# Gate and up of a mixture-of-experts kernel: 64-column weight blocks held stationary on each half of the array

## The chip, the cores and the metric

One core of one Trainium2 chip. The time is the device time of one execution, in microseconds; lower is better. Three executions of the kernel before took 2014.86, 2016.68 and 2017.67 us, so the median is 2016.68 us.

## The reference, cut to what matters

A two-layer encoder trunk on 512 tokens of 1024 channels, fp32. Each layer has a mixer (layer 0: Fourier mixing beside attention; layer 1: spatial gating) and then a mixture of 64 experts of which each token takes 8, plus one shared expert. The change touches the experts only:

```python
def expert_block(args):
    toks, rw, e = args
    xb = x_pad[toks]
    hb = jax.nn.silu(xb @ w_gate[e]) * (xb @ w_up[e])
    return (hb @ w_down[e]) * rw[:, None].astype(xb.dtype)
...
routed = jax.ops.segment_sum(yb.reshape(P, D), row_tok, num_segments=T + 1)[:T]
```

`w_gate[e]` and `w_up[e]` are 1024 x 256, `w_down[e]` is 256 x 1024. The tokens come from a routing by sigmoid scores, so the number of rows per expert varies.

## The kernel before, in words

**Experts.** The kernel runs over all 64 experts of a layer in order, with up to 96 token rows each (`NB = 96`; what exceeds them goes through an overflow path afterwards). The first 8 experts and the last 4 are written out; those between run in a loop of four experts (a quad). Layer 0 and layer 1 have the same code.

**Weights.** SP loads an expert's gate, up and down weights, 1 MB each, into one of four slots of a ring in SBUF (lines 493 to 512). The load for expert n+4 waits until the down projection of expert n is done (`down_mm`), since both use the same slot.

**Tokens.** GpSimd gathers an expert's rows four experts ahead with three indirect DMAs (line 1555). VectorE turns them into `xgT`, with channels on partitions, two experts ahead (line 1312).

**TensorE, per expert** (`expert_step`, line 684): `gate_up` with the 96 tokens stationary and the weights moving. Eight steps over the 1024 channels put gate and up side by side into one PSUM bank, 96 rows by 2 x 256 columns. Then comes `down` of the expert before, four matmuls of 512 columns. Last, `turn_hidden` waits for the product of Silu(gate) and up (`h_done`) and transposes it into a second bank, as `down` needs it with the hidden channels on partitions. In each quad's first step `slot_table` also computes the next quad's tables (20 small matmuls). Every matmul goes through the helper on line 543, so its line is always L543; the transposes are L668.

**ScalarE** takes Silu of gate (line 977), scales the second half of the result of the expert before (line 969), and copies the transposed product to SBUF (line 981). **VectorE** multiplies Silu by up (line 1328), turns tokens for expert n+2, builds the quad's tables, and scales the first half of the result (line 1320).

**Results.** They go into two buffers `ysb`. GpSimd adds them to the sum in memory with an indirect DMA (line 1576). Its order is: gather for expert n+4, then scatter for expert n. Before a scatter it waits for the scatter before, since both add to the same rows:

```python
pool.wait_ge(y_dve, n + (base + 1))
pool.wait_ge(y_act, n + (base + 1))
if not (first and u == 0):
    pool.wait_ge(scattered[1 - b], ...)
```

After a layer's last scatter the sum is read back and the next norm begins.

Of the kernel before, what the change touches and what calls it, by code (L numbers as in the profile page):

```python
# [12 lines left out]
ALU = mybir.AluOpType  # L13
ACT = mybir.ActivationFunctionType
# [4 lines left out]
D = 1024  # L19
T = 512  # L20
NT = T // P
NK = D // P
# [10 lines left out]
E = 64  # L33
FE = 256
FC = FE // P
# [10 lines left out]
NB = 96  # L46
# [3 lines left out]
BLOCKS = NB // 32  # L50
# [7 lines left out]
IT_EXP = (6, 6 + E + 7)  # L58
# [4 lines left out]
def slot_of(item):  # L63
    return item % SLOTS
# [7 lines left out]
def build(nc, t, out):  # L72

    with ExitStack() as ctx:
# [3 lines left out]
        def sem(name):  # L78
            return ctx.enter_context(nc.semaphore(name))


        ring = sb("ring", [P, SLOTS, SLOT])
# [5 lines left out]
        ident = consts[:, 0:128]  # L88
# [16 lines left out]
        def carve(*sizes):  # L105
            at, got = 0, []
            for n in sizes:
                got.append(work[:, at:at + n])
                at += n
            assert at <= 13000, at  # L110
            return got
# [39 lines left out]
        router = work[:, 12424:12424 + NK * E].rearrange("p (j e) -> p j e", j=NK)  # L151
        rb_w = work[:, 12936:12936 + E]
        (_, sc_w, sel_w, selm_w, rep_w, m8_w, g_w, cmp_w, rank_w, mask_w, tab_w, pe_w, pi_w,
         ix_w, ix4_w, place_w, sh_w, xgT_w, sil_w, h_w, hT_w, y_w) = carve(
            96, NT * E, NT * E, NT * E, NT * E, 256 + 32, 160, 3 * 256, NT * E, NT * E // 2,
            NT * E * 3, 4 * NT * NB // 2, 24 + 8, 4 * E + 16, BLOCKS * (E + 8), 4 * NB, 2 * D, 2 * NK * NB, 2 * FE, 2 * FE, 2 * FC * NB, 2 * D)
        scores, sel, selm, rep = (w.rearrange("p (t e) -> p t e", t=NT) for w in (sc_w, sel_w, selm_w, rep_w))
        m8 = m8_w[:, 0:256].rearrange("p (t g k) -> p t g k", t=NT, g=N_EGROUPS)
        v8 = m8_w[:, 256:288].rearrange("p (t k) -> p t k", t=NT)
# [24 lines left out]
        xT_w = xT[:].rearrange("p j t -> p (j t)")  # L184
        sh_down = xT_w[:, 0:2048].rearrange("p (c d) -> p c d", c=FC)
        xgT = xgT_w.rearrange("p (b j s) -> p b j s", b=2, j=NK)
        sil = sil_w.rearrange("p (b f) -> p b f", b=2)
        hid = h_w.rearrange("p (b f) -> p b f", b=2)
        hT = hT_w.rearrange("p (b c s) -> p b c s", b=2, c=FC)
        of_sil = sil_w[:, 0:FC * NB].rearrange("p (c s) -> p c s", c=FC)  # L190
        ysb = y_w.rearrange("p (b d) -> p b d", b=2)
# [7 lines left out]
        ps = ctx.enter_context(nc.psum_tensor("ps", [P, 8, 512], F32))  # L199
# [27 lines left out]
        def expert(slot):  # L227
            w = ring[:, slot, :]
            return (w[:, 0:2048].rearrange("p (j f) -> p j f", j=NK),
                    w[:, 2048:4096].rearrange("p (j f) -> p j f", j=NK),  # L230
                    w[:, 4096:6144].rearrange("p (c d) -> p c d", c=FC))
# [33 lines left out]
        gathered = [sem(f"gathered{b}") for b in range(4)]  # L265
        scattered = [sem(f"scattered{b}") for b in range(2)]
        xgT_done = sem("xgT_done")
        gu_mm, silu_done, h_done, h_tr, hT_done = (sem(n) for n in ("gu_mm", "silu_done", "h_done", "h_tr", "hT_done"))
        down_mm, y_dve, y_act = sem("down_mm"), sem("y_dve"), sem("y_act")
        counts_read = sem("counts_read")  # L270
        acc_ready, acc_in, acc_sum = sem("acc_ready"), [sem(f"acc_in{tt}") for tt in range(NT)], sem("acc_sum")
# [270 lines left out]
        def mm(o, lhsT, rhs, first, last):  # L542
            return nc.tensor.matmul(o, lhsT, rhs, start=first, stop=last)  # L543

        @block.tensor
        def _(pe):
# [35 lines left out]
            def moe(l):  # L582
# [10 lines left out]
                g, u, _ = expert(slot_of(IT_SH0 if l == 0 else IT_SH1))  # L593
# [26 lines left out]
                for tt in range(NT):  # L620
                    ins = mm(ps[:, 5, NT * E:(NT + 1) * E], ones, maskb[:, tt, :], tt == 0, tt == NT - 1)
# [22 lines left out]
                base = l * E  # L644
# [10 lines left out]

                def gate_up(n, u):

                    w = ring[:, slot_of(IT_EXP[l] + u), 0:4096].rearrange("p (a j f) -> p j a f", a=2, j=NK)
                    for j in range(NK):
                        ins = mm(ps[0:NB, 2, :].rearrange("p (a f) -> p a f", a=2), xgT[:, u % 2, j, :], w[:, j, :, :],  # L660
                                 j == 0, j == NK - 1)
                    ins.then_inc(gu_mm, 1)

                def turn_hidden(n, u):

                    pe.wait_ge(h_done, n + (base + 1))
                    for c in range(FC):
                        ins = nc.tensor.transpose(ps[:, 3, c * NB:(c + 1) * NB], hid[0:NB, u % 2, c::FC], ident[0:NB, 0:NB])  # L668
                    ins.then_inc(h_tr, 1)

                def down(n, u, first):

                    d = expert(slot_of(IT_EXP[l] + u))[2]
                    pe.wait_ge(hT_done, n + (base + 1))
                    if not first:
                        pe.wait_ge(y_dve, n + base)
                        pe.wait_ge(y_act, n + base)
                    for hf in range(2):
                        for c in range(FC):
                            ins = mm(ps[0:NB, 4 + hf, :], hT[:, u % 2, c, :], d[:, c, hf * 512:(hf + 1) * 512],  # L680
                                     c == 0, c == FC - 1)
                    ins.then_inc(down_mm, 1)

                def expert_step(n, u, first=False, second=False, shared=()):

                    slot = slot_of(IT_EXP[l] + u)

                    pe.wait_ge(slot_full[slot], (n - u) * (PER_ITEM // SLOTS) + full_value(IT_EXP[l] + u))
                    pe.wait_ge(xgT_done, n + (base + 1))
                    gate_up(n, u)  # L690
                    for k in shared:
                        shared_down(k)
                    if not first:
                        down(n - 1, (u - 1) % SLOTS, second)
                    turn_hidden(n, u)

                slot_table(1)
                pe.wait_ge(sh_silu, 2 * (l + 1))
# [38 lines left out]
            for g in range(4):  # L737
                for j in range(NK):
                    ins = mm(ps[:, g, :], win(j)[:, g * P:(g + 1) * P], xT[:, j, :], j == 0, j == NK - 1)
# [170 lines left out]
        def _(act):  # L910
# [38 lines left out]
            def moe(l):  # L949
# [21 lines left out]

                def expert_step(n, u, first):
                    b = u % 2
                    act.wait_ge(gu_mm, n + (base + 1))
                    if not (first and u < 2):
                        act.wait_ge(h_done, n + (base - 1))
                    nc.scalar.activation(sil[0:NB, b, :], ps[0:NB, 2, 0:FE], ACT.Silu).then_inc(silu_done, 1)  # L977
                    if not (first and u == 0):
                        half_out(n - 1, 1 - b, first and u < 3)
                    act.wait_ge(h_tr, n + (base + 1))  # L980
                    nc.scalar.activation(hT[:, b, :, :], ps[:, 3, 0:FC * NB].rearrange("p (c s) -> p c s", c=FC), ACT.Copy)\
                        .then_inc(hT_done, 1)

                def quad(q, first):
                    act.wait_ge(idx_done, q + (l * QUADS + 1))
# [122 lines left out]
        def _(dve):  # L1108
# [64 lines left out]
            def moe(l):  # L1173
# [149 lines left out]
                def expert_step(n, u, turn, first, between):  # L1323
                    b = u % 2
                    dve.wait_ge(silu_done, n + (base + 1))
                    if not (first and u < 2):
                        dve.wait_ge(h_tr, n + (base - 1))
                    nc.vector.tensor_tensor(hid[0:NB, b, :], sil[0:NB, b, :], ps[0:NB, 2, FE:2 * FE], ALU.mult).then_inc(h_done, 1)  # L1328
                    if turn:
                        turn_tokens(n + 2, (u + 2) % SLOTS, b)  # L1330
                    between()
                    if not (first and u == 0):
                        half_out(n - 1, 1 - b, first and u < 3)
# [348 lines left out]
```

## Time and profile before

| | us |
|---|---|
| median of three executions | 2016.68 |
| the profiled execution | 2017.64 |
| its span, first to last instruction | 2015.8 |
| TensorE busy in the span | 1916.1 |
| VectorE, ScalarE, GpSimd busy | 633.2, 280.1, 678.4 |
| weight loads into the array busy | 860.4 |

An fp32 matmul is one call in the code and stands in the trace as two loads of the stationary operand (PEld) and two matmuls (PE). The duration of a matmul record reaches from its start to its modelled end, so records that follow each other overlap; the pace is read from their starts or from the chain of waits. The mean granted clock of TensorE was 0.981 of 2.4 GHz.

### The profile page before, as it was taken

Reading aid. Unit: us, or ns where it says so; the run is one execution under the profiler, and the core shown is the slowest. Engines: PE = TensorE matmul, PEld = TensorE weight load, DVE = VectorE, ACT = ScalarE, POOL = GpSimd, SP = SyncE. Lnnn points to the kernel's source line nnn. Section 1 sums busy time; section 2 is a strip of 40 time slices with the busy share of each in tenths; the row PEclk is TensorE's granted clock in tenths of the full one; section 3 lists DMA queues with packets and bytes.
Section 4 is the critical chain, followed back from the end, with each engine's and each line's share of the span. In section 5 each row is a group of like instructions: output and inputs, shape, how many; then the busy total and the mean of one; then the engine's idle time right before and its main releaser. Section 6 shows DMA issues by size and latency. Waiting matters only on the chain.

```text
span 2015.8 us, 21350 instructions
## 1 busy us (share of the span) xinstructions
PE 1916.1 (95%) x5836; PEld 860.4 (43%) x5837; DVE 633.2 (31%) x1320; ACT 280.1 (14%) x585; POOL 678.4 (34%) x800
## 2 busy tenths in 40 slices
PE   6999989999999999999939999899999999999992
PEld 4576453444444444444324455344444444444430
DVE  4544352223222223222143146222232222232214
ACT  0144110111111111111102112011111111111110
POOL 0100014344444444444220000434445444444432
PEclk9999999999999999999969999999999999999996
DMA  6520046899999999999852124688999999999973
GB/s 268 151 105 1 32 187 249 287 346 334 339 348 344 342 350 325 334 347 337 300 173 90 56 105 167 223 297 313 349 339 350 339 338 344 346 342 347 337 271 99
DMA packets 102781, 531.69 MB, mean 264 GB/s; under 512 B 19484, under 2 KB 21276, under 8 KB 52816
## 3 DMA queue, kind: packets, MB, share of 16 engines
q1 hardware_dynamic: 65808, 435.58, 57.4%
q0 software_dynamic: 31568, 81.34, 15.8%
q10 hardware_dynamic: 5360, 14.20, 2.0%
q8 instruction: 25, 0.41, 0.1%
q14 instruction: 20, 0.16, 0.0%
HBM read 492.15 MB, written 49.61 MB: 269 GB/s over the span
## 4 chain that ended last, share of the span: by engine, by line
PE 94%; DMA 2%; DVE 2%; issue 1%; ACTq 0%; POOL 0%; POOLq 0%; ACT 0%; SPq 0%; DVEq 0%
PE ps L543 90%; PE ps L668 1%; DMA sum<-work 1%; PE ps L806 1%; PE ps L558 1%; DVE xres L1127 1%; DMA xperm<-tokens,work 0%; DMA lnp<-in_ln_in_b 0%; DVE work L1116 0%; DVE xres L1130 0%; DMA xperm<-sum 0%; POOL xperm L1555 0%; ACTq L998 0%; POOL xres L1599 0%; POOLq L1530 0%
## 5 line engine op out<-in xcount | busy, mean ns | idle before, releaser
L543 PE MATMUL ps<-ring,work 128*96 128x512 f32 (+1 forms) x3200 | 1402.0, 594 | 11.4 <-DVE work L1312 9.8
L543 PEld LDWEIGHTS ps<-ring,work 128*96 128x96 f32 (+1 forms) x3200 | 521.2, 166 | 794.7 <-issue 790.2
L1555 POOL DMA_INDIRECT xperm<-tokens,work x384 | 406.1, 1058 | 198.5 <-POOL work L1550 109.2
L1576 POOL DMA_INDIRECT sum<-work x128 | 188.8, 1475 | 599.8 <-issue 599.8
L1328 DVE TENSOR_TENSOR work<-work,ps 96x256 f32<-96x256 f32 x128 | 53.4, 417 | 868.4 <-ACT work L977 868.4
L977 ACT ACTIVATE work<-ps 96x256 f32<-96x256 f32 x128 | 48.7, 380 | 861.1 <-PE ps L543 849.1
L543 PE MATMUL ps<-ring,xT 128*128 128x512 f32 (+1 forms) x384 | 156.1, 565 | 0.3 <-DVE xT L1468 0.3
L1320 DVE TENSOR_SCALAR work<-ps,work 96x512 f32<-96x512 f32 x128 | 95.5, 746 | 168.7 <-PE ps L543 168.6
L969 ACT ACTIVATE work<-ps,work 96x512 f32<-96x512 f32 x128 | 87.5, 683 | 435.9 <-PE ps L543 435.9
L543 PE MATMUL ps<-xT,ring 128*128 128x512 f32 (+2 forms) x352 | 139.9, 555 | 0.0
L1523 POOL DMA_DIRECT2D tokens<-xperm x8 | 4.5, 558 | 394.5 <-ACT xperm L930 394.5
L1312 DVE STREAM_TRANSPOSE work<-xperm 128x768 f32<-128x768 f32 x128 | 123.9, 968 | 11.2 <-DMA xperm<-tokens,work 11.2
L543 PE MATMUL ps<-work 128*96 (+4 forms) x928 | 107.1, 252 | 0.0
L543 PEld LDWEIGHTS ps<-ring,xT 128*128 128x128 f32 x384 | 73.3, 194 | 76.0 <-issue 73.9
L1550 POOL COPY work<-work 128x3 int32 (+1 forms) x128 | 81.1, 633 | 59.9 <-DVE work L1285 59.9
L543 PEld LDWEIGHTS ps<-xT,ring 128*128 128x128 f32 x352 | 64.8, 193 | 68.7 <-issue 65.0
L543 PEld LDWEIGHTS ps<-work 128*96 128x96 bf16 (+1 forms) x928 | 81.9, 155 | 6.7 <-issue 4.1
L668 PEld LDWEIGHTS ps<-consts,work 96*128 96x128 f32 x256 | 50.0, 196 | 66.6 <-issue 62.9
L1257 DVE TENSOR_TENSOR work<-work,consts 128x384 bf16<-128x384 f32 x128 | 66.4, 526 | 1.3 <-issue 0.3
L558 PE MATMUL ps<-consts,xres 128*128 128x128 f32 x128 | 20.4, 311 | 45.9 <-DVE xres L1130 45.9
L668 PE MATMUL ps<-consts,work 96*128 96x96 f32 x256 | 46.8, 263 | 2.0 <-DVE work L1328 2.0
L558 PEld LDWEIGHTS ps<-consts,xres 128*128 128x128 f32 x128 | 18.8, 197 | 51.7 <-DVE xres L1130 31.6
(136 smaller groups left out, 743.0 us busy)
## 6 DMA issues: line engine op xcount, KB each, us to landing
ring<-in_exp_w_gate SPq DMA_DIRECT2D x128, 1024.0 KB, 6.5
ring<-in_exp_w_up SPq DMA_DIRECT2D x128, 1024.0 KB, 8.8
ring<-in_exp_w_down SPq DMA_DIRECT2D x128, 1024.0 KB, 12.6
xperm<-tokens,work POOLq DMA_INDIRECT x384, 5.6
ring<-in_o_w_in SPq DMA_DIRECT2D x8, 768.0 KB, 6.5
sum<-work POOLq DMA_DIRECT2D x8, 512.0 KB, 9.7
tokens<-xperm POOLq DMA_DIRECT2D x8, 512.0 KB, 2.9
xperm<-sum ACTq DMA_DIRECT2D x8, 512.0 KB, 5.3
```

Of the source, the lines that this page charges most:

```text
L543: return nc.tensor.matmul(o, lhsT, rhs, start=first, stop=last)
L558: ins = nc.tensor.transpose(ps[:, 4 + (2 * tt + hf) % 4, k * P:(k + 1) * P], xres[:, tt, j::NK], ident)
L668: ins = nc.tensor.transpose(ps[:, 3, c * NB:(c + 1) * NB], hid[0:NB, u % 2, c::FC], ident[0:NB, 0:NB])
L969: nc.scalar.activation(ysb[0:NB, b, 512:1024], ps[0:NB, 5, :], ACT.Copy, scale=w_slot[0:NB, bass.ds(m, 1)]).then_inc(y_act, 1)
L977: nc.scalar.activation(sil[0:NB, b, :], ps[0:NB, 2, 0:FE], ACT.Silu).then_inc(silu_done, 1)
L1257: nc.vector.tensor_tensor(pick[:, b, :, :], bc(rankm[:, :, bass.ds(e, 1)], [P, NT, NB]), bc(iota.unsqueeze(1), [P, NT, NB]), ALU.is_equal) ...
L1312: nc.vector.transpose(xgT[:, b, :, :].rearrange("p j (k s) -> p k j s", s=32), xg[:, u, :, :].rearrange("p k (j f) -> p k j f", f=32)).the ...
L1320: nc.vector.tensor_scalar(ysb[0:NB, b, 0:512], ps[0:NB, 4, :], w_slot[0:NB, bass.ds(m, 1)], None, ALU.mult)\
L1328: nc.vector.tensor_tensor(hid[0:NB, b, :], sil[0:NB, b, :], ps[0:NB, 2, FE:2 * FE], ALU.mult).then_inc(h_done, 1)
L1550: pool.tensor_copy(idx4_cur[:, BLOCKS * u:BLOCKS * (u + 1)], idx4_tab[:, bass.ds(n * BLOCKS, BLOCKS)]).then_inc(idx_cp, 1)
L1555: pool.indirect_dma_start(out=xg[0:rows, u, k, :], out_offset=None, in_=xs[l].rearrange("t (a c) -> (t a) c", a=4), in_offset=bass.Indirec ...
L1576: by_rows(n, ROW_STEPS, ROW_STEPS[1:], lambda rows: pool.indirect_dma_start(out=acc[l], out_offset=bass.IndirectOffsetOnAxis(ap=idx_cur[0: ...
```

## The change

Gate and up are computed with the weights stationary. `gate_up` loops over the two tensors (banks 2 and 3), the two blocks of hidden channels, the eight steps over the channels, and the two halves: each matmul holds 64 columns of the weights and streams the 96 tokens, and its result goes to partitions 0 to 63 or 64 to 127. The hidden channels are then on partitions already, so `turn_hidden`, the transposes and ScalarE's copy of them are gone, and VectorE writes the product straight into `hT`. Gate and up have a semaphore each (`g_mm`, `u_mm_e`). The next expert's gate now waits for the product of this one, as the banks are not doubled. The buffer of the product before the transposition is dropped. SP's waits for the slots stay as they were.

```diff
--- before.py
+++ after.py
@@ -151,9 +151,9 @@
         router = work[:, 12424:12424 + NK * E].rearrange("p (j e) -> p j e", j=NK)
         rb_w = work[:, 12936:12936 + E]
         (_, sc_w, sel_w, selm_w, rep_w, m8_w, g_w, cmp_w, rank_w, mask_w, tab_w, pe_w, pi_w,
-         ix_w, ix4_w, place_w, sh_w, xgT_w, sil_w, h_w, hT_w, y_w) = carve(
+         ix_w, ix4_w, place_w, sh_w, xgT_w, sil_w, hT_w, y_w) = carve(
             96, NT * E, NT * E, NT * E, NT * E, 256 + 32, 160, 3 * 256, NT * E, NT * E // 2,
-            NT * E * 3, 4 * NT * NB // 2, 24 + 8, 4 * E + 16, BLOCKS * (E + 8), 4 * NB, 2 * D, 2 * NK * NB, 2 * FE, 2 * FE, 2 * FC * NB, 2 * D)
+            NT * E * 3, 4 * NT * NB // 2, 24 + 8, 4 * E + 16, BLOCKS * (E + 8), 4 * NB, 2 * D, 2 * NK * NB, 2 * FC * NB, 2 * FC * NB, 2 * D)
         scores, sel, selm, rep = (w.rearrange("p (t e) -> p t e", t=NT) for w in (sc_w, sel_w, selm_w, rep_w))
         m8 = m8_w[:, 0:256].rearrange("p (t g k) -> p t g k", t=NT, g=N_EGROUPS)
         v8 = m8_w[:, 256:288].rearrange("p (t k) -> p t k", t=NT)
@@ -184,8 +184,7 @@
         xT_w = xT[:].rearrange("p j t -> p (j t)")
         sh_down = xT_w[:, 0:2048].rearrange("p (c d) -> p c d", c=FC)
         xgT = xgT_w.rearrange("p (b j s) -> p b j s", b=2, j=NK)
-        sil = sil_w.rearrange("p (b f) -> p b f", b=2)
-        hid = h_w.rearrange("p (b f) -> p b f", b=2)
+        sil = sil_w[:, 0:2 * FC * NB].rearrange("p (b f) -> p b f", b=2)
         hT = hT_w.rearrange("p (b c s) -> p b c s", b=2, c=FC)
         of_sil = sil_w[:, 0:FC * NB].rearrange("p (c s) -> p c s", c=FC)
         ysb = y_w.rearrange("p (b d) -> p b d", b=2)
@@ -265,7 +264,7 @@
         gathered = [sem(f"gathered{b}") for b in range(4)]
         scattered = [sem(f"scattered{b}") for b in range(2)]
         xgT_done = sem("xgT_done")
-        gu_mm, silu_done, h_done, h_tr, hT_done = (sem(n) for n in ("gu_mm", "silu_done", "h_done", "h_tr", "hT_done"))
+        g_mm, u_mm_e, silu_done, h_done = (sem(n) for n in ("g_mm", "u_mm_e", "silu_done", "h_done"))
         down_mm, y_dve, y_act = sem("down_mm"), sem("y_dve"), sem("y_act")
         counts_read = sem("counts_read")
         acc_ready, acc_in, acc_sum = sem("acc_ready"), [sem(f"acc_in{tt}") for tt in range(NT)], sem("acc_sum")
@@ -655,23 +654,19 @@
 
                 def gate_up(n, u):
 
-                    w = ring[:, slot_of(IT_EXP[l] + u), 0:4096].rearrange("p (a j f) -> p j a f", a=2, j=NK)
-                    for j in range(NK):
-                        ins = mm(ps[0:NB, 2, :].rearrange("p (a f) -> p a f", a=2), xgT[:, u % 2, j, :], w[:, j, :, :],
-                                 j == 0, j == NK - 1)
-                    ins.then_inc(gu_mm, 1)
-
-                def turn_hidden(n, u):
-
+                    for bank, w in ((2, expert(slot_of(IT_EXP[l] + u))[0]), (3, expert(slot_of(IT_EXP[l] + u))[1])):
+                        for c in range(FC):
+                            for j in range(NK):
+                                for half in range(2):
+                                    ins = mm(ps[64 * half:64 * half + 64, bank, c * NB:(c + 1) * NB],
+                                             w[:, j, 128 * half + c:128 * half + 128:FC], xgT[:, u % 2, j, :],
+                                             j == 0, j == NK - 1)
+                        ins.then_inc(g_mm if bank == 2 else u_mm_e, 1)
+
+                def down(n, u, first):
+
+                    d = expert(slot_of(IT_EXP[l] + u))[2]
                     pe.wait_ge(h_done, n + (base + 1))
-                    for c in range(FC):
-                        ins = nc.tensor.transpose(ps[:, 3, c * NB:(c + 1) * NB], hid[0:NB, u % 2, c::FC], ident[0:NB, 0:NB])
-                    ins.then_inc(h_tr, 1)
-
-                def down(n, u, first):
-
-                    d = expert(slot_of(IT_EXP[l] + u))[2]
-                    pe.wait_ge(hT_done, n + (base + 1))
                     if not first:
                         pe.wait_ge(y_dve, n + base)
                         pe.wait_ge(y_act, n + base)
@@ -687,12 +682,13 @@
 
                     pe.wait_ge(slot_full[slot], (n - u) * (PER_ITEM // SLOTS) + full_value(IT_EXP[l] + u))
                     pe.wait_ge(xgT_done, n + (base + 1))
+                    if not first:
+                        pe.wait_ge(h_done, n + base)
                     gate_up(n, u)
                     for k in shared:
                         shared_down(k)
                     if not first:
                         down(n - 1, (u - 1) % SLOTS, second)
-                    turn_hidden(n, u)
 
                 slot_table(1)
                 pe.wait_ge(sh_silu, 2 * (l + 1))
@@ -971,15 +967,12 @@
 
                 def expert_step(n, u, first):
                     b = u % 2
-                    act.wait_ge(gu_mm, n + (base + 1))
+                    act.wait_ge(g_mm, n + (base + 1))
                     if not (first and u < 2):
                         act.wait_ge(h_done, n + (base - 1))
-                    nc.scalar.activation(sil[0:NB, b, :], ps[0:NB, 2, 0:FE], ACT.Silu).then_inc(silu_done, 1)
+                    nc.scalar.activation(sil[:, b, :], ps[:, 2, 0:FC * NB], ACT.Silu).then_inc(silu_done, 1)
                     if not (first and u == 0):
                         half_out(n - 1, 1 - b, first and u < 3)
-                    act.wait_ge(h_tr, n + (base + 1))
-                    nc.scalar.activation(hT[:, b, :, :], ps[:, 3, 0:FC * NB].rearrange("p (c s) -> p c s", c=FC), ACT.Copy)\
-                        .then_inc(hT_done, 1)
 
                 def quad(q, first):
                     act.wait_ge(idx_done, q + (l * QUADS + 1))
@@ -1323,9 +1316,11 @@
                 def expert_step(n, u, turn, first, between):
                     b = u % 2
                     dve.wait_ge(silu_done, n + (base + 1))
+                    dve.wait_ge(u_mm_e, n + (base + 1))
                     if not (first and u < 2):
-                        dve.wait_ge(h_tr, n + (base - 1))
-                    nc.vector.tensor_tensor(hid[0:NB, b, :], sil[0:NB, b, :], ps[0:NB, 2, FE:2 * FE], ALU.mult).then_inc(h_done, 1)
+                        dve.wait_ge(down_mm, n + (base - 1))
+                    nc.vector.tensor_tensor(hT[:, b, :, :], sil[:, b, :].rearrange("p (c s) -> p c s", c=FC),
+                                            ps[:, 3, 0:FC * NB].rearrange("p (c s) -> p c s", c=FC), ALU.mult).then_inc(h_done, 1)
                     if turn:
                         turn_tokens(n + 2, (u + 2) % SLOTS, b)
                     between()
```

## Rows read from the trace of the kernel before

**Rows 1.** The page, part 1: busy us (share of the span) x instructions.
```profile
PE 1916.1 (95%) x5836; PEld 860.4 (43%) x5837; DVE 633.2 (31%) x1320; ACT 280.1 (14%) x585; POOL 678.4 (34%) x800
```

**Rows 2.** Chain of waits, 690 to 760 us: start, duration, engine and line.
```profile
693.43 0.20 PE ps L668 x2
693.63 10.30 PE ps L543 x24
...
704.13 11.65 PE ps L543 x44
...
747.49 11.65 PE ps L543 x44
```

**Rows 3.** Busy time by stretch: PE, PEld, DVE, ACT, POOL, granted clock, DMA share, GB/s.
```profile
433.47:953.77 520.30, 520.30 (x1489) 212.87 (x1489) 139.24 (x286) 61.48 (x145) 240.86 (x288) 1.00 0.98 341
1400.00:1900.00 500.00, 500.00 (x1440) 204.97 (x1440) 135.25 (x280) 59.40 (x139) 234.78 (x276) 1.00 0.98 344
```

**Rows 4.** The scatter's line: durations, who waited for it, landing.
```profile
L1576 POOL DMA_INDIRECT sum<-work x128: 1417/1474/1499, 324.9 to 1982.0; - x128
...
POOL sum L1576: 390.6, 92
...
DMA to landing us min/median/max: 4.7/8.8/10.5
```

**Rows 5.** Timeline of GpSimd: the first and last of six scatters (line 1576).
```profile
438.08 1.49 POOL L1576 DMA_INDIRECT sum<-work  x1 [5.04 <-issue]
...
490.72 1.48 POOL L1576 DMA_INDIRECT sum<-work  x1 [3.55 <-issue]
```

**Rows 6.** Timeline of all engines: Silu, product, scaling and copy of one expert.
```profile
700.53 0.38 ACT L977 ACTIVATE work<-ps 96x256 f32<-96x256 f32 x1 [6.07 <-PE ps L543]
...
700.95 0.42 DVE L1328 TENSOR_TENSOR work<-work,ps 96x256 f32<-96x256 f32 x1 [6.62 <-ACT work L977]
...
704.15 0.68 ACT L969 ACTIVATE work<-ps,work 96x512 f32<-96x512 f32 x1 [3.23 <-PE ps L543]
...
704.73 0.32 ACT L981 ACTIVATE work<-ps 128x192 f32<-128x192 f32 x1
```

**Rows 7.** Timeline of TensorE: stretches of small matmuls and what starts after them.
```profile
255.73 5.47 PE L543 MATMUL ps<-work,xT 128*128 128x64 f32 x48
261.04 5.38 PE L543 MATMUL ps<-xT,ring 128*128 128x384 f32 x16
...
1261.87 0.84 PE L543 MATMUL ps<-work 128*96 128x6 bf16 x16
1262.57 0.65 PE L543 MATMUL ps<-work,tok_all 128*128 128x384 bf16 x3
```

**Rows 8.** Groups by shape (stationary 128*columns, then moving): busy us, mean ns, idle.
```profile
L543 PE MATMUL ps<-ring,work 128*96 128x512 f32 x3072 | 1346.5, 594 | 11.4 <-DVE work L1312 9.8 <-ACT work L981 1.6
...
L543 PE MATMUL ps<-work 128*128 128x128 f32 x64 | 7.3, 275 | 0.0
...
L543 PEld LDWEIGHTS ps<-ring,work 128*96 128x96 f32 x3072 | 497.1, 165 | 765.5 <-issue 761.8 <-ACT work L981 1.9
```

**Rows 9.** Timeline: first experts of layer 0 on TensorE, last scatter of the layer.
```profile
300.83 9.71 PE L543 MATMUL ps<-ring,work 128*96 128x512 f32 x16 [4.85 <-DVE work L1312]
311.53 0.48 PE L668 MATMUL ps<-consts,work 96*128 96x96 f32 x2 [0.98 <-DVE work L1328]
311.85 10.46 PE L543 MATMUL ps<-ring,work 128*96 128x512 f32 x24
...
1017.34 1.43 POOL L1576 DMA_INDIRECT sum<-work  x1 [7.08 <-issue]
```

**Rows 10.** Weight loads: issue to landing; the last load of layer 0; its use.
```profile
ring<-in_exp_w_down SPq DMA_DIRECT2D x128, 1024.0 KB, 12.6
...
974.77 0.33 SPq L496 DMA_DIRECT2D ring<-in_exp_w_gate  x1
...
995.63 10.47 PE L543 MATMUL ps<-ring,work 128*96 128x512 f32 x24
```

More of the change, by code:

```diff
@@ L656, in gate_up @@
                 def gate_up(n, u):
-                    w = ring[:, slot_of(IT_EXP[l] + u), 0:4096].rearrange("p (a j f) -> p j a f", a=2, j=NK)
-                    for j in range(NK):
-                        ins = mm(ps[0:NB, 2, :].rearrange("p (a f) -> p a f", a=2), xgT[:, u % 2, j, :], w[:, j, :, :],
-                                 j == 0, j == NK - 1)
-                    ins.then_inc(gu_mm, 1)
-                def turn_hidden(n, u):
-                    pe.wait_ge(h_done, n + (base + 1))
-                    for c in range(FC):
-                        ins = nc.tensor.transpose(ps[:, 3, c * NB:(c + 1) * NB], hid[0:NB, u % 2, c::FC], ident[0:NB, 0:NB])
-                    ins.then_inc(h_tr, 1)
+                    for bank, w in ((2, expert(slot_of(IT_EXP[l] + u))[0]), (3, expert(slot_of(IT_EXP[l] + u))[1])):
[6 more added lines that the diff above has]
+                        ins.then_inc(g_mm if bank == 2 else u_mm_e, 1)
                 def down(n, u, first):
                     d = expert(slot_of(IT_EXP[l] + u))[2]
-                    pe.wait_ge(hT_done, n + (base + 1))
+                    pe.wait_ge(h_done, n + (base + 1))
                     if not first:
```

## The prediction

> **What bounds the kernel now.** I read the engine totals first [rows 1]: TensorE is busy 95% of the span, every other engine at most 34%. The chain of work says the same of the mixture-of-experts stage, and gives the period [rows 2]: 24 matmul records in 10.30 us, two transposes in 0.20 us, and in every fourth expert 20 more records of the slot table (11.65 - 10.30 = 1.35 us). From 704.13 to 747.49 us are four experts, 43.36 us or **10.84 us each** (10.30 + 0.20 + 1.35/4). An fp32 matmul stands as two load records and two matmul records, so the 24 are 8 matmuls of gate and up and 4 of down; one record of 512 columns takes 10.30/24 = 429 ns. TensorE never pauses there.
>
> TensorE is not alone at its limit, and that caps what the change can give. Over 48 experts the DMA engines are busy 0.98 of the time [rows 3]: 0.98 x 10.84 = **10.62 us** of DMA per expert. And the scatters into the sum are a chain of their own. GpSimd starts one only when the one before has landed; it waited for itself 92 times, 390.6 us in all, and the median landing takes 8.8 us [rows 4]. Where they follow close, five intervals take 490.72 - 438.08 = 52.64 us, **10.53 us** each [rows 5]; 8.8 us of it is the landing. Three resources thus lie at 10.84, 10.62 and 10.53 us.
>
> **What the change does, part by part.**
>
> Removed, per expert: 16 records of 512 columns (16 x 0.429 = 6.87 us) and the two transposes (0.20 us). ScalarE loses its copy of the turned product (0.32 us), off the path [rows 6].
>
> Added: 2 tensors x 2 column blocks x 8 steps x 2 halves = 64 matmuls, so 128 records with a load of 64 columns and 96 moving columns each. No row of before has this shape. Moving: 429/512 = 0.84 ns per column, so 96 columns take 80 ns. Loading: 48 matmuls with 128-column fp32 loads and 64 moving columns start over 261.04 - 255.73 = 5.31 us, 111 ns each [rows 7], while 64 moving columns alone would be 54 ns; with 128 moving columns it is 7.3/64 = 114 ns [rows 8]. So the load sets that pace and lies under the stream: 111/128 = 0.87 ns per column, 55 ns for 64. From below, 96-column bf16 loads come at (1262.57 - 1261.87)/16 = 44 ns [rows 7], which would make 29 ns of 64.
>
> What 128 records cost depends on whether the two halves, different columns of the array and different partitions of the same bank, work at once:
> (a) both halves stream and load side by side: 128 x 80/2 = 5.1 us; the loads, 128 x 55/2 = 3.5 us, lie under them.
> (b) streams side by side, loads one after another: 128 x 55 = 7.1 us; with every second load exposed, 128 x (80 + 55)/2 = 8.6 us.
> (c) streams one after another: 128 x 80 = 10.3 us.
> The row says only that full-width loads and streams overlap and nothing of two halves. I take (a): the halves share no column and no partition of the result, and nothing in the rows makes one wait for the other's data. The ends are 5.1 and 10.3 us, with a worse one below.
>
> The Trainium skill's page TensorEngine Tiling (Array Packing), section Key Properties, states that tiles of the array can load weights and multiply in parallel; by it gate and up would take the 5.1 us of (a). The same section says that changing the tiling mode drains the engine, which speaks against the change, since the mode would change twice per expert. No row here shows such a change.
>
> For going between half-width and full-width work I take 0 to 0.33 us per expert from a row: a 512-column record lasts 594 ns [rows 8] but a new one starts every 429, so a tail of 165 ns is normally covered, and it could be exposed twice.
>
> Sum for TensorE with (a): 5.1 + 3.43 (down, 8 x 0.429) + 0.34 (slot table) + 0 to 0.33 = 8.9 to 9.2 us, 1.6 to 1.9 us less than now. But the period cannot fall below the DMA's 10.62 and the scatter chain's 10.53.
>
> Waits. Gate of expert n now waits until VectorE has made the product of n-1, because both banks have one buffer; queued behind it on TensorE are gate, up and the next down. The product is out 0.84 us after the old matmuls ended (Silu at 700.53, product until 701.37 [rows 6]); Silu now starts when gate is done, under up. Cover is down of n-2, 3.43 us, so it costs nothing, except between the first two experts of a layer, where no down lies between: the transposes show 0.98 us of idle there today [rows 9], twice in all. VectorE's new wait for down of n-2 is met before gate of n starts. The two activations become 128x192 in place of 96x256; the copy of 128x192 takes 0.32 us against 0.38, so nothing. Slots are freed by the finished down before and after; no DMA is added or moved, and no wait on SP's or GpSimd's queue.
>
> Where the stall goes: TensorE waits on weights and on the results buffer instead. The lead is used up first: the last expert's weights are issued at 974.77 [rows 10] and its down part lands 12.6 us later in the median, about 988, while its gate starts at 995.63. With both buffers of the results waiting for scatters, TensorE cannot run more than two experts ahead of that chain.
>
> Per layer, for the likeliest case: scatters run from 324.9 [rows 4] to 1017.34 [rows 9], 63 intervals of 10.99 us. At 10.65 us (DMA 10.62, a little over it) they take 671 us, 21 us less. The first comes earlier: gate and up of two experts and one down today fill 300.83 to 322.3 [rows 9], the first part at half the pace; with 5.1 us in place of 6.87 and the half pace kept, about 4 us less. Together 25 us, in two layers 50: the profiled execution's 2017.64 - 50 = **1968 us** (the median 2016.68 is 1 us below it). Bounds: at 10.53 us 29 + 4 per layer, so 1951; at 10.84 us 9 + 4, so 1991.
>
> **Rivals.** A difference within 0.2% (4 us) cannot be told from no change here.
>
> B, loads in line: TensorE needs 7.1 + 3.43 + 0.34 = 10.87 to 11.2 us, 0.03 to 0.36 more than now, times 128: 2021 to 2064; with every second load exposed 12.4 to 12.7 us, so +200 to +240, up to 2260. For it: loads of 0.87 ns per column have one pace whatever moves. Against it: two halves of the array need not share a way in. It decides as soon as gate and up pass 10.84 - 3.77 = 7.07 us, 55 ns a record.
>
> C, the change does not do what it says, and the halves work in turn: 10.3 + 3.77 = 14.0 to 14.4 us, +3.2 to +3.5, times 128: 2430 to 2470. For it: no row shows two matmuls at once. This is the one mechanism that ends far on the other side.
>
> D, no load lies under any stream: 128 x (80 + 55) = 17.3 us, a period of 21.0, +10.2 x 128: about 3320. Against it: 429 ns records with loads of 165 ns hidden in all 3072 of them [rows 8].
> The Trainium skill's TensorE: Matmul & The Clock Gate, part on packing small matmuls, section The mechanism, says that a load overlaps a running matmul only when the row group differs; both halves here use all 128 rows, so by it the time would be that of D. The trace disagrees for full-width work.
>
> E, the scatter chain stretches: (a) holds, but with DMA always backlogged every landing takes the longest time seen, 10.5 us [rows 4]. With the 1.73 us left of 10.53 that is 12.2 us, +1.2 x 63 - 4 per layer: 2165. It decides from a period of 11.05 us on. Against it: DMA is at 0.98 already.
>
> F, gains and drains cancel: B's lower end or a chain at 11.0 us, 2013 to 2021.
>
> **How the numbers follow.** A 0.48, B 0.26 (0.03 of it within 4 us), C 0.15, D 0.03, E 0.04, F 0.04. Faster 0.48, same 0.07, slower 0.45. The prediction is that of A, 1968, with a range of its own of 1950 to 1992. The range for 8 in 10 takes in A with a little room below, B, E and F: 1945 to 2260; it leaves out C and D.
>
> **What would show it.** Right: half-width matmul records that start in pairs, about 40 ns apart on average, gate and up in 5 to 6 us, a period of 10.5 to 10.8 us, TensorE idle 1 us or more per expert behind DMA, DMA share 0.99, scatters close behind one another. B: records 55 to 68 ns apart and TensorE without idle time. C: 80 ns apart. Wrong would also be a wait for the product of the expert before, or a granted clock that falls because TensorE pauses (it is 1.00, the 2.4 GHz level, in [rows 3]).

## The result and the profile after

| | before | after |
|---|---|---|
| median, us (executions) | 2016.31 (4) | 1888.70 (4, 1886.85 to 1891.86) |
| ratio, 95% interval | 1 | 0.9368, 0.9356 to 0.9380 |
| the profiled execution, its span, us | 2017.64, 2015.8 | 1889.03, 1887.1 |
| mean granted clock of TensorE | 0.981 | 0.967 |

The change makes the kernel 127.6 us faster. The forecast was 1968, a gain of 49. The sign was right, but the time is 56 us below the lower end of the wider range (1945), so the floor that the forecast put under the period was wrong.

The page: part 1 (busy us, share of the span, instructions), the counterpart of [rows 1]; the weights' queue of part 3 (packets, MB, packet time as a share of 16 engines' span); and the shares by engine in the chain that ended last, of part 4:
```profile
PE 1753.0 (93%) x19916; PEld 1188.1 (63%) x19917; DVE 630.7 (33%) x1320; ACT 245.8 (13%) x457; POOL 667.9 (35%) x800
...
q1 hardware_dynamic: 65808, 435.58, 57.7%
...
DMA 41%; PE 41%; issue 9%; POOLq 4%; DVE 2%; POOL 1%; ACTq 0%; ACT 0%; DVEq 0%; SPq 0%
```
TensorE has 14,080 records more (128 experts x (128 - 16 - 2)) and is busy 163 us less. ScalarE lost its 128 copies. TensorE's share of the chain is now no larger than the DMA's. The queue's row of before is this:
```profile
q1 hardware_dynamic: 65808, 435.58, 57.4%
```
The same packets took 0.577 x 1887.1 = 1089 us per engine, against 0.574 x 2015.8 = 1157 before. They got 6% shorter though they were asked for sooner.

The timeline of TensorE in the middle of layer 0 (start, duration, records, in brackets the idle time before and what ended it), where before a step took 10.50 or 11.85 us [rows 2]:
```profile
700.97 0.66 PE L542 MATMUL ps<-work 128*96 x12
703.27 0.57 PE L542 MATMUL ps<-work 128*96 x4 [1.64 <-DVE work L1250]
...
704.60 6.95 PE L542 MATMUL ps<-work,ring 128*64 128x96 f32 x128
711.48 3.67 PE L542 MATMUL ps<-ring,work 128*96 128x512 f32 x8
715.09 5.50 PE L542 MATMUL ps<-work,ring 128*64 128x96 f32 x128
720.52 3.67 PE L542 MATMUL ps<-ring,work 128*96 128x512 f32 x8
724.12 5.51 PE L542 MATMUL ps<-work,ring 128*64 128x96 f32 x128
```
From 715.09 to 720.52 are 128 records in 5.43 us, 42 ns each; from 715.09 to 724.12 is one expert, **9.03 us**. Record by record, two start 6 to 7 ns apart and the next two 82.5 ns after them, which is about one stream of 96 columns (80 ns by the prediction's row). So the two halves stream at the same time. The 141 ns that one load lasts (by shape, below) lie under the streams.

Where TensorE waited (us in total, times, the longest):
```profile
PE ps L542 <- DVE work L1250: 24.9, 17, 3.8
...
PE ps L542 <- DVE work L1322: 1.2, 2, 0.6
```
L1250 is the choice of rows for a quad's tables, and L1322 the product, whose new wait costs 0.6 us at the head of each layer. What stands before L1250 is seen in GpSimd's and VectorE's timeline ahead of the wait at 703.27 (the scatter, the last of the three gathers behind it, the token turn, the choice):
```profile
690.52 1.49 POOL L1571 DMA_INDIRECT sum<-work  x1 [4.37 <-issue]
...
695.86 0.93 POOL L1550 DMA_INDIRECT xperm<-tokens,work  x1 [0.30 <-issue]
...
701.70 0.98 DVE L1305 STREAM_TRANSPOSE work<-xperm 128x768 f32<-128x768 f32 x1 [3.71 <-DMA xperm<-tokens,work]
702.60 0.52 DVE L1250 TENSOR_TENSOR work<-work,consts 128x384 bf16<-128x384 f32 x1
```
The choice is queued on VectorE behind the turn, the turn waits for the gather, and GpSimd issues the gather only when it is past the scatter ahead of it. Before that scatter GpSimd stood idle for 4.37 us; the chain of waits has the landing of the scatter before it there, 9.25 us from 679.38. So the scatter chain holds TensorE up, and it does so at the slot tables.

By shape (busy, mean ns of one, idle), the counterpart of [rows 8]:
```profile
L542 PE MATMUL ps<-work,ring 128*64 128x96 f32 x16384 | 721.0, 250 | 11.2 <-DVE work L1305 10.0 <-DVE work L1322 1.2
...
L542 PEld LDWEIGHTS ps<-work,ring 128*64 128x64 f32 x16384 | 697.2, 141 | 98.4 <-issue 83.4 <-DVE work L1305 14.9
```

Busy time by stretch, the counterpart of [rows 3] (PE, PEld, DVE, ACT, POOL, granted clock, DMA share, GB/s). The first reaches from the 11th scatter to the 57th; the others are the stretch up to the end of the wait above, and two behind it:
```profile
434.63:886.39 451.76, 440.62 (x6484) 320.47 (x6481) 134.28 (x279) 46.69 (x92) 227.78 (x276) 0.98 1.01 374
...
692.00:703.27 11.27, 9.63 (x149) 7.24 (x149) 3.90 (x7) 1.70 (x3) 5.59 (x9) 1.00 1.03 390
703.27:711.50 8.23, 8.23 (x137) 7.49 (x137) 0.50 (x1) 0.33 (x1) 3.45 (x5) 0.79 1.02 372
711.50:720.00 8.50, 8.50 (x128) 6.12 (x128) 4.28 (x12) 1.01 (x2) 5.09 (x7) 1.00 0.94 304
```
The DMA moves 374 GB/s where it moved 341, while its busy share went from 0.98 to 1.01. After the wait the granted clock is 0.79 over 8.23 us, so part of that stretch ran at 1.2 GHz, and its expert's gate and up take 6.88 us (704.60 to 711.48) in place of 5.43.

GpSimd's timeline, the counterpart of [rows 5] and [rows 9]: the scatters (line 1571) number 1, 11, 16, 58 and 64 of layer 0.
```profile
320.35 1.48 POOL L1571 DMA_INDIRECT sum<-work  x1 [2.35 <-issue]
...
434.63 1.48 POOL L1571 DMA_INDIRECT sum<-work  x1 [4.25 <-issue]
...
481.84 1.47 POOL L1571 DMA_INDIRECT sum<-work  x1 [2.95 <-issue]
...
897.56 1.47 POOL L1571 DMA_INDIRECT sum<-work  x1 [4.83 <-issue]
...
953.26 1.42 POOL L1571 DMA_INDIRECT sum<-work  x1 [4.92 <-issue]
```
The same of before, number 11 and 58:
```profile
448.83 1.48 POOL L1576 DMA_INDIRECT sum<-work  x1 [3.90 <-issue]
...
959.11 1.47 POOL L1576 DMA_INDIRECT sum<-work  x1 [5.46 <-issue]
```
With the first and last of before (324.9 and 1017.34, [rows 4, 9]) this is the account of a layer. The first scatter comes 4.6 us earlier. Ten intervals take 114.3 us in place of 123.9, 9.6 less. The 47 of the middle take 462.9 in place of 510.3, **9.85 us each in place of 10.86**, 47.4 less. The last six take 2.5 less. Together 64.1 us; the second layer gives as much (its last scatter starts at 1853.6, 128.4 us before that of [rows 4]).

The chain of waits after, from one scatter to the next:
```profile
481.84 7.82 DMA sum<-work
489.96 0.29 POOLq L1525
490.28 0.15 POOLq L1525
490.56 0.12 issue
490.72 0.11 issue
490.86 0.54 issue
491.61 7.57 DMA sum<-work
```
The landing of the scatters between 434 and 897 us, from the view of their line, after:
```profile
DMA to landing us min/median/max: 5.4/7.9/9.3
```
and before, over the same stretch:
```profile
DMA to landing us min/median/max: 7.9/8.7/10.0
```
A scatter, 7.82 us to its landing, 1.95 us of GpSimd's registers and issue (491.61 - 481.84 - 7.82), the next scatter: this is what sets the pace now. The landing itself is 0.8 us shorter than before.

### The profile page after: what moved, and what is told of

Its sections match the earlier page's. It is cut to its first block, busy times and chain, and to the rows that moved or that the text cites. A ratio compares the mean times of both kernels' runs of the same rounds, so it can differ in the third digit from the quotient of the medians.

```text
span 1887.1 us, 49501 instructions
## 1 busy us (share of the span) xinstructions
PE 1753.0 (93%) x19916; PEld 1188.1 (63%) x19917; DVE 630.7 (33%) x1320; ACT 245.8 (13%) x457; POOL 667.9 (35%) x800
## 3 DMA queue, kind: packets, MB, share of 16 engines
q1 hardware_dynamic: 65808, 435.58, 57.7%
## 4 chain that ended last, share of the span: by engine, by line
DMA 41%; PE 41%; issue 9%; POOLq 4%; DVE 2%; POOL 1%; ACTq 0%; ACT 0%; DVEq 0%; SPq 0%
PE ps L542 39%; DMA sum<-work 38%; POOLq L1525 3%; DMA xperm<-tokens,work 3%; PE ps L802 1%; PE ps L557 1%; POOL xperm L1550 1%; DVE xres L1120 1%; POOLq L1531 1%; DMA lnp<-in_ln_in_b 0%; DVE work L1109 0%; DVE xres L1123 0%; POOL sum L1571 0%; POOL work L1545 0%; DMA xperm<-sum 0%
## 5 line engine op out<-in xcount | busy, mean ns | idle before, releaser
L542 PEld LDWEIGHTS ps<-work,ring 128*64 128x64 f32 x16384 | 697.2, 141 | 98.4 <-issue 83.4
L542 PE MATMUL ps<-work,ring 128*64 128x96 f32 x16384 | 721.0, 250 | 11.2 <-DVE work L1305 10.0
L542 PE MATMUL ps<-ring,work 128*96 128x512 f32 (+1 forms) x1152 | 526.3, 601 | 6.4 <-DVE work L1313 4.8
L1550 POOL DMA_INDIRECT xperm<-tokens,work x384 | 397.0, 1034 | 198.6 <-POOL work L1545 109.3
L542 PEld LDWEIGHTS ps<-ring,work 128*96 128x96 f32 (+1 forms) x1152 | 182.0, 166 | 262.3 <-issue 248.4
L1322 DVE TENSOR_TENSOR work<-work,ps 128x192 f32<-128x192 f32 x128 | 45.3, 354 | 606.0 <-PE ps L542 463.7
L542 PE MATMUL ps<-work 128*96 (+4 forms) x928 | 115.3, 253 | 25.1 <-DVE work L1250 24.9
L542 PEld LDWEIGHTS ps<-work 128*96 128x96 bf16 (+1 forms) x928 | 88.4, 154 | 49.7 <-issue 46.7
L973 ACT ACTIVATE work<-ps 128x192 f32<-128x192 f32 x128 | 42.4, 331 | 392.1 <-PE ps L542 392.1
L1250 DVE TENSOR_TENSOR work<-work,consts 128x384 bf16<-128x384 f32 x128 | 67.0, 531 | 0.1
L557 PEld LDWEIGHTS ps<-consts,xres 128*128 128x128 f32 x128 | 18.7, 197 | 53.7 <-DVE xres L1123 33.7
```

Source lines behind the costliest of these rows:

```text
L557: ins = nc.tensor.transpose(ps[:, 4 + (2 * tt + hf) % 4, k * P:(k + 1) * P], xres[:, tt, j::NK], ident)
L973: nc.scalar.activation(sil[:, b, :], ps[:, 2, 0:FC * NB], ACT.Silu).then_inc(silu_done, 1)
L1250: nc.vector.tensor_tensor(pick[:, b, :, :], bc(rankm[:, :, bass.ds(e, 1)], [P, NT, NB]), bc(iota.unsqueeze(1), [P, NT, NB]), ALU.is_equal) ...
L1322: nc.vector.tensor_tensor(hT[:, b, :, :], sil[:, b, :].rearrange("p (c s) -> p c s", c=FC), ps[:, 3, 0:FC * NB].rearrange("p (c s) -> p c ...
L1550: pool.indirect_dma_start(out=xg[0:rows, u, k, :], out_offset=None, in_=xs[l].rearrange("t (a c) -> (t a) c", a=4), in_offset=bass.Indirec ...
```

## The experiments

There are two theories of the result. Theory 1: TensorE alone set the pace before. The DMA's busy share and the landing of 8.8 us were no floors; both shorten when TensorE asks sooner, down to a scatter chain of about 9.8 us. Theory 2: the DMA was a floor, and the change lowered it because weights are no longer streamed as the moving operand. Other rivals stand with each run. Ratios are to the kernel before, on the same chip.

**The full width of the array in place of two halves** (32 matmuls of 128 stationary columns per expert):
```diff
-                                for half in range(2):
-                                    ins = mm(ps[64 * half:64 * half + 64, bank, c * NB:(c + 1) * NB],
-                                             w[:, j, 128 * half + c:128 * half + 128:FC], xgT[:, u % 2, j, :],
-                                             j == 0, j == NK - 1)
+                                ins = mm(ps[:, bank, c * NB:(c + 1) * NB], w[:, j, c::FC], xgT[:, u % 2, j, :],
+                                         j == 0, j == NK - 1)
```


> The changed kernel with gate and up in blocks of 128 columns over the whole array, 32 matmuls or 64 records, in place of 128 records on two halves. Theory 1 (the scatters' chain and the weights set the pace, TensorE has slack; the DMA engines' busy share of the kernel before was no floor, it held packets that waited because the weight queue ran dry at the end of each load): a 128-column load comes at 111 ns, gate and up take 7.1 us, TensorE needs 7.1 + 3.43 + 0.34 = 10.9 us per expert and is the bound again: 2000 to 2030 us, and 8 KB weight packets lengthen again (bandwidth near 341 GB/s at a share near 0.98). Theory 2 (weights streamed through TensorE from the ring slowed the transfers into the ring): the same time, but with no weights streamed the packets stay short: the DMA share falls to about 0.90 at 340 GB/s.

Measured 2073.19 us, ratio 1.0282 (1.0262 to 1.0303). TensorE's timeline, and under it the busy times from 433 to 933 us:
```profile
605.72 7.67 PE L542 MATMUL ps<-work,ring 128*128 128x96 f32 x64
613.23 3.60 PE L542 MATMUL ps<-ring,work 128*96 128x512 f32 x8
```
```profile
433.00:933.00 500.00, 500.00 (x3402) 402.75 (x3401) 128.49 (x268) 44.90 (x89) 218.55 (x267) 1.00 0.93 328
```
64 records in 7.51 us are 117 ns each, a little over the 111 to 114 of [rows 7, 8], so the price was set too low and the time came out 2% above the 2030 expected at most. TensorE has no idle time and a step is about 11.3 us with its part of the tables. The halves are thus not a detail of the change: weights held at full width lose. The weight queue took 0.556 x 2071.2 = 1152 us, as long as before, though gate and up are not streamed here (down still is). That speaks against theory 2.

**The kernel before with six of eight channel steps** (the other two are left out of the result):
```diff
-                    for j in range(NK):
+                    for j in range(NK - 2):
...
-                                 j == 0, j == NK - 1)
+                                 j == 0, j == NK - 3)
```


> The kernel before with gate and up over 6 of the 8 steps of channels; the other two steps are left out of the result. TensorE needs 10.84 - 4 x 0.429 = 9.12 us per expert and streams the weights as before. Theory 1: any shortening of TensorE does what the halves did, so the time falls to 1880 to 1910 us and the bandwidth in the experts' stage rises to 365 to 375 GB/s at a share near 1.0. Theory 2: weights are still streamed, packets stay long, 10.6 us of DMA per expert holds: 1985 to 2005 us at about 345 GB/s.

Measured 1876.56 us, ratio 0.9307 (0.9288 to 0.9326), a little under the 1880 expected at least. The busy times from 433 to 933 us, and the page's queue row:
```profile
433.00:933.00 500.00, 478.10 (x1350) 197.68 (x1348) 145.29 (x293) 66.11 (x155) 246.10 (x298) 0.98 1.01 376
```
```profile
q1 hardware_dynamic: 65808, 435.58, 57.8%
```
Weights are streamed here as before, and the DMA still goes to 376 GB/s and its weight packets to 0.578 x 1876.5 = 1085 us. The scatters 11 to 58 come 9.79 us apart, close to the 9.85 of the kernel after. So the halves are not needed for this, a shorter step of TensorE is enough. Theory 1 holds and theory 2 falls.

**Two sums in place of one, after** (scatters of even and odd experts do not wait for each other; the odd sum is zeroed at the start like the first, and left out of the result):
```diff
-                    if not (first and u == 0):
-                        pool.wait_ge(scattered[1 - b], (n - u) * 8 + (16 * ((u + 1) // 2) + 16 * (l * E // 2)))
...
-                        out=acc[l], out_offset=bass.IndirectOffsetOnAxis(ap=idx_cur[0:rows, u:u + 1], axis=0),
+                        out=(acc, odd)[b][l], out_offset=bass.IndirectOffsetOnAxis(ap=idx_cur[0:rows, u:u + 1], axis=0),
```


> The changed kernel with even and odd experts scattered into two sums in memory, so that a scatter no longer waits for the one before it; only the even sum is read back, the odd experts are left out of the result. Theory 1: the chain of 9.75 us per expert is gone, the next bounds are TensorE at 5.44 + 3.43 + 0.34 + 0.17 = 9.4 us and the DMA engines at 9.6 to 9.9: 1845 to 1875 us. Theory 2 (the DMA engines, busy 1.01, are the bound): within 6 us of the changed kernel's 1889.

Measured 1848.91 us, ratio 0.9170 (0.9154 to 0.9185), 40 us under the kernel after. The stretch and TensorE's waits:
```profile
433.00:933.00 500.00, 484.27 (x7176) 348.68 (x7172) 143.21 (x295) 53.03 (x104) 250.51 (x300) 1.00 1.02 383
```
```profile
PE ps L543 <- DMA ring<-in_exp_w_down: 21.0, 25, 2.0
```
The wait for the tables is gone and the weights are waited for, at 383 GB/s. So the scatter chain was the bound after. What bounds this run in turn is mostly TensorE's 9.4 us: between 434 and 897 us it is idle for 6.3 of the 463 us, behind down weights. The rest of the idle time in the stretch above lies at the end of the layer.

**The same in the kernel before**, the same edit, the odd sum left out again:

> The kernel before with even and odd experts scattered into two sums, no scatter waiting for the one before; only the even sum is read back, the odd experts are left out. Theory 1 (TensorE at 10.84 us per expert alone set the pace before, the scatters' chain only followed it): 2000 to 2016 us, the few us from the shorter end of each layer. Rival (the chain at 10.5 us already took part in the pace): below 1995 us.

Measured 2010.99 us, ratio 0.9972 (0.9960 to 0.9983). The chain of waits still shows TensorE alone, one quad from 703.97 to 747.33, 43.36 us as in [rows 2]:
```profile
703.97 11.65 PE ps L544 x44
...
747.33 11.65 PE ps L544 x44
```
Before the change the scatter chain cost 5 us in all.

**One and three more matmuls per expert, after** (256 columns each, a result that nothing reads):
```diff
+                    mm(ps[0:NB, 0, 0:256], xgT[:, u % 2, 0, :], expert(slot)[0][:, 0, :], True, True)
                     gate_up(n, u)
```


> The changed kernel with one matmul of 256 columns more per expert on TensorE (two records of 216 ns, 0.43 us), whose result nobody uses. Theory 1 and theory 2: TensorE waits 0.4 us per expert on average already, so at most 15 us more, below 1905. If TensorE were the bound: 128 x 0.43 = 55 us more, 1944.

> The changed kernel with three matmuls of 256 columns more per expert on TensorE (1.29 us), whose results nobody uses. Theory 1 (TensorE needs 9.4 us and waits for the chain up to 9.8): it is the bound again at 9.4 + 1.3 = 10.7 us, 0.9 us more than 9.8 in 126 experts: 1990 to 2010 us. If the chain's pace is a wait beside TensorE's work (added, not covered): 128 x 1.29 = 165 us more, 2054.

Measured 1906.54 us with one, ratio 0.9452 (0.9433 to 0.9471), and 1995.36 with three, 0.9895 (0.9875 to 0.9915). The stretch with one, then with three:
```profile
433.00:933.00 500.00, 496.71 (x7232) 362.93 (x7228) 141.94 (x290) 50.97 (x101) 244.69 (x298) 1.00 1.01 371
```
```profile
433.00:933.00 500.00, 500.00 (x6901) 365.44 (x6898) 133.74 (x281) 46.91 (x93) 231.60 (x282) 1.00 0.99 347
```
The first costs 17.8 us where 128 x 0.43 = 55 are issued: some 0.3 of the 0.43 us is covered, a little less than theory 1 asked (at most 15). The two further ones cost 88.8 where 110 are issued, and TensorE has no idle time again. At three the DMA is back at 347 GB/s, the landing between 434 and 897 us at a median of 8.6 and the weight queue at 0.577 x 1994.4 = 1151 us. The short packets and landings of the change go away when TensorE sets the pace again at 10.66 us from scatter to scatter; it takes only 1.29 us.

**The halves one after the other** (the loop over halves outside that over channels):
```diff
-                            for j in range(NK):
-                                for half in range(2):
+                            for half in range(2):
+                                for j in range(NK):
```


> The changed kernel with the loop over the halves outside the loop over the eight steps: 16 records of one half, then 16 of the other; the same 128 records. Theory 1 (two halves stream at once only when their records follow each other in the queue): 80 to 85 ns per record but at the switches, 10.2 to 10.9 us of gate and up, TensorE 14.0 to 14.7 us per expert: 2420 to 2510 us. Rival (the array takes records of the other half from far behind in the queue): 41 ns stay and the time stays within 15 us of 1889.

Measured 2265.83 us, ratio 1.1236 (1.1214 to 1.1259): between the two expectations. TensorE's timeline:
```profile
607.27 8.91 PE L542 MATMUL ps<-work,ring 128*64 128x96 f32 x128
616.11 3.67 PE L542 MATMUL ps<-ring,work 128*96 128x512 f32 x8
```
128 records in 8.84 us are 69 ns each. Inside one half they start 82 to 83 ns apart. At each switch some five records of the other half start between the last of this one, at pauses of 6 to 77 ns. So both halves work at once only where the records of the other half stand close behind in the program. Issuing them in turn, record by record, is worth 5.43 against 8.84 us.

**Two sums, both read back** (the second is added onto the first in SBUF by a DMA; nothing left out), built on the kernel after. Besides the two sums, as above, the additions now wait for `odd_in`:
```diff
-                for tt in range(1, NT):
+                for tt in range(NT):
                     pool.wait_ge(acc_in[tt], 16 * (l + 1))
+                    pool.dma_start(xperm[:, tt, :], odd[l][tt * P:(tt + 1) * P, :], accum_op=ALU.add).then_inc(odd_in[tt], 16)
```


> The changed kernel with two sums, both read back: the odd one is added by a DMA on top of the even one in SBUF before the residual is added. Nothing is left out. Theory 1: the 1849 us of the run with one sum read, and 3 to 8 us per layer for four more transfers at its end: 1855 to 1868 us, faster than both kernels.

Measured 1867.60 us, ratio 0.9265 (0.9250 to 0.9281), 21 us under the kernel after. The chain at the end of layer 0 shows what the second sum costs:
```profile
932.97 4.31 DMA xperm<-sum
...
937.85 10.90 DMA xperm<-odd
```
At the end of layer 0 10.90 us and 0.53 of issue are added. At the end of layer 1 it is 9.72 us (1830.15 to 1839.87 in the same chain), so about 21 us in all, where 3 to 8 us per layer were expected. The run that left the odd sum out is 18.7 us faster.

**Gate and up loaded as soon as their slot part is read**, first in the kernel before, then on the joined sums (there with `u_mm_e` in place of `gu_mm`); the down part still waits for the finished down:
```diff
+                if down_free is not None:
+                    sp.wait_ge(down_mm, down_free)
...
-                        sp.wait_ge(down_mm, i * SLOTS + (l * E + u - SLOTS + 1))
-                        load_expert(l, i * SLOTS + u, slot_of(IT_EXP[l] + u))
+                        sp.wait_ge(gu_mm, i * SLOTS + (l * E + u - SLOTS + 1))
+                        load_expert(l, i * SLOTS + u, slot_of(IT_EXP[l] + u), i * SLOTS + (l * E + u - SLOTS + 1))
```


> The kernel before, but SP loads gate and up of expert n+4 as soon as gate and up of expert n are computed and only the down part waits for the finished down, so that the weight queue always holds more than one load. Nothing is left out. Theory 1 (TensorE at 10.84 us set the pace; the busy share of 0.98 held waiting packets of a queue that ran dry): the time stays within 8 us of 2016, but the 8 KB packets shorten from 349 to about 320 ns and the DMA share falls to 0.90 to 0.93 at the same 341 GB/s. Rival (the share was work): share and packets as before.

> The changed kernel with two sums, both read back, and with gate and up of a slot loaded as soon as they are computed. Nothing is left out. Theory 1: with the chain of scatters gone, TensorE (9.4 us) and DMA (share 1.02) lie at the same pace; deeper weight queue takes away the 21 us of waits for down weights at most: 1850 to 1868 us. Rival (slots freed whole were holding the kernel back): below 1845 us.

In the kernel before it gives 2016.55 us, ratio 0.9998 (0.9988 to 1.0008): the time as expected, the DMA not. The stretch of [rows 3] and the queue:
```profile
433.47:953.77 520.30, 520.30 (x1490) 212.87 (x1489) 139.24 (x286) 61.49 (x145) 243.57 (x288) 1.00 0.97 341
```
```profile
q1 hardware_dynamic: 65808, 435.58, 57.2%
```
The packets stayed long (0.572 x 2015.0 = 1153 us) and the share is 0.97, where 0.90 to 0.93 was expected; on this point the rival was right. So why they lengthen isn't settled: earlier slots didn't shorten them.

On the joined sums it gives **1856.94 us, ratio 0.9211 (0.9196 to 0.9226)**, the best version, 32 us under the kernel after. The waits for weights fall from 21.5 us to these:
```profile
PE ps L546 <- DMA ring<-in_exp_w_down: 13.3, 17, 1.9
```
Here TensorE sets the pace again: it has 97% of the chain of waits from 434 to 860 us, and the scatters 11 to 58 come 9.44 us apart. Yet the weight queue takes only 0.582 x 1852.6 = 1078 us.

## Why the prediction was wrong

**The step that failed** is the one that closes TensorE's sum: "But the period cannot fall below the DMA's 10.62 and the scatter chain's 10.53." Both numbers were read rightly and neither was a floor. 10.62 was busy share times period in a run that TensorE paced, and it took this share for work that could not be done faster. The same 65,808 packets take 1151 to 1160 us per engine in all six runs where TensorE has no idle time in the middle stretch (before, two sums on before, early slots on before, full width, halves in turn, three extra matmuls), and 1078 to 1099 in the six others. With the DMA busy 0.98 of the time at 341 GB/s a higher rate looked impossible; when TensorE asked sooner, the rate rose to 374 (the change) and 383 GB/s (two sums). 10.53 was 8.8 + 1.73 with a landing measured in the same kind of run. Between 434 and 897 us its median is 8.6 to 8.7 in those five of the six that keep one chain, and 7.9 to 8.0 where TensorE is ahead and one chain is kept (after, one extra, six steps).

**What is there in its place.** The scatter chain is the bound, as the forecast had it among three, but at 9.85 us: about 7.9 to landing and 1.9 of GpSimd. In the prediction's own account, 63 intervals at 10.65 gave 21 us; 57 of them now save about 1.0 us each.

**What held.** (a), both halves at once: a pair takes 82.5 ns against 80, so the 64 pairs take 5.28 us against 5.1. No row of before showed this; it was a choice with a chance of about a half, and it came out. TensorE's step, 9.03 + 0.34 = 9.37 us, is 0.17 above the 8.9 to 9.2 of the sum. Of the 9.03, the pairs are 5.28 and down is 3.43; 0.32 are left for the two changes of width, inside the 0 to 0.33 that were allowed.

The Trainium skill's TensorEngine Tiling (Array Packing), section Key Properties, says both that tiles work in parallel and that a change of mode drains. The trace agrees with the first, and the 0.32 us is all that the second can have cost here.

B, C and D fall with the 42 ns per record, F with the time. The Trainium skill's TensorE: Matmul & The Clock Gate, section The mechanism, ties the overlap of a load to another row group. These records disagree: all are on 128 rows, with loads of 141 ns, and one starts every 42 ns.

E fell: the landing got shorter, not longer. The product's wait shows in two places, as forecast, at 0.6 us each (0.98). The first scatter came 4.6 us earlier (about 4).

**What was off besides.** TensorE was to be idle 1 us or more per expert behind DMA. It is idle (451.76 - 440.62) / 46 = 0.24 us per expert, behind the tables and so behind the scatters. A further part of its lead goes into stretches at a lower clock, which the forecast had listed as a sign of being wrong: the mean clock fell from 0.981 to 0.967, and in the 46 experts three gate and up parts took 6.26 to 7.02 us in place of 5.43. They stand behind the three longest of the seven waits for tables (1.64 to 3.77 us). With 9.03 + 0.34 = 9.37 against 9.85, TensorE's real lead is under half a microsecond; the run with one extra matmul agrees, where 0.43 us more cost 0.14.

**What stays open.** Why packets and landings get shorter. It isn't the streaming of weights (full width, six steps), and earlier free slots for gate and up alone don't do it (early slots). Nor does TensorE have to be ahead: in the last run it sets the pace, and the packets are among the shortest. What the twelve runs show is an order by pace: the weight queue takes 1151 to 1160 us where scatters 11 to 58 come 10.66 us apart or more, and 1078 to 1099 where they come 9.98 us apart or less. Nothing here tells whether the cause is the order in which weight loads, gathers and scatters meet.

## What to carry to other kernels

A busy share near 1, or a latency, that is read from a run that another engine paces need not be a floor; here neither was. Before capping a gain with it, shorten the pacing engine by leaving work out and see whether the share or the latency gives way. When the pacing engine gets faster, look for the next serial chain (here a scatter, its landing and GpSimd's hand-over) and split it. The two column halves of TensorE paid here only with their matmuls alternating in the program (1889 us against 2266 one half after the other, and 2016 before).

## What the runs showed of the hardware

- Two 64-column fp32 matmul records on the two halves start 6 to 7 ns apart, the next two 82.5 ns later; with blocks of one half in a row only about five records of the other get ahead of a switch (69 ns per record on average against 42).
- The page's DMA share isn't bounded by 1 and doesn't measure room: 0.98 at 341 GB/s, 1.01 at 374, 1.02 at 383, and 0.83 at 291 with packets as long as at 0.98 (0.509 x 2264.4 = 1153 us for the weight queue with halves in turn).
- A wait of 1.64 us of TensorE was followed by 8.23 us with a mean granted clock of 0.79, and 42 ns per half-width record became 54 (6.88 us / 128).
